# PEER block on one core: all up products first, down sums held in PSUM, and 128 tokens by gathered rows

**Trace summary.** One profiled execution on the slowest core, in us unless ns is written; L12 is line 12 of the kernel. 1 busy time (PEld: TensorE's weight loads), 2 busy tenths in 40 slices (PEclk: granted clock), 3 DMA queues, 4 the chain that ended last, 5 costly groups with the idle time before them and its releaser, 6 DMA issues.

```text
span 2233.8 us, 28542 instructions
## 1 busy us (share of the span) xinstructions
PE 2107.9 (94%) x9494; PEld 1656.4 (74%) x9494; DVE 1288.3 (58%) x2522; ACT 756.6 (34%) x1053; POOL 462.5 (21%) x255
## 2 busy tenths in 40 slices
PE   1999997989999999999999998999999999999996
PEld 1455555655887888888888886777778888888885
DVE  4205555325029778788688564444547666666664
ACT  1123355423333443443443452222323323232231
POOL 1003215300334234234234332211210000000000
PEclk9989996579999999999999999999999999999998
DMA  8111114310223345345345454432346555555550
GB/s 308 64 68 46 46 68 151 114 57 19 85 90 137 126 145 221 135 160 198 137 178 190 167 221 138 137 98 94 117 131 218 188 191 197 196 191 193 196 174 38
DMA packets 160263, 314.20 MB, mean 141 GB/s; under 512 B 9584, under 2 KB 75152, under 8 KB 158016
## 3 DMA queue, kind: packets, MB, share of 16 engines
q1 hardware_dynamic: 158960, 309.37, 39.8%
q0 software_dynamic: 1232, 3.94, 0.5%
HBM read 252.45 MB, written 60.82 MB: 140 GB/s over the span
## 4 chain that ended last, share of the span: by engine, by line
PE 82%; issue 6%; DVE 5%; ACT 3%; POOL 2%; DMA 2%; SPq 0%; DVEq 0%; POOLq 0%; ACTq 0%
PE bank L1623 10%; PE bank L1624 10%; PE bank L1625 10%; PE bank L1523 9%; PE bank L1525 9%; PE bank L1524 9%; PE bank L1311 6%; PE bank L1606 4%; PE bank L1305 4%; POOL ulo L530 2%; PE bank L1332 2%; PE bank L1432 1%; PE bank L1544 1%; PE bank L1454 1%; PE bank L1465 1%
## 5 line engine op out<-in xcount | busy, mean ns | idle before, releaser
L530 POOL TENSOR_TENSOR ulo<-uraw,uhi 128x1024 fp32r<-128x1024 f32 x144 | 357.9, 2486 | 839.4 <-ACT uhi L690 839.4
L1523 PE MATMUL bank<-hhi,uhi 128*128 128x512 f32 x1136 | 448.3, 395 | 2.3 <-POOL ulo L530 2.0
L1524 PE MATMUL bank<-hlo,uhi 128*128 128x512 f32 x1136 | 442.8, 390 | 0.0
L1525 PE MATMUL bank<-hhi,ulo 128*128 128x512 f32 x1136 | 442.8, 390 | 0.0
L1623 PE MATMUL bank<-vhi,ahi 128*128 128x512 f32 x1024 | 400.5, 391 | 18.0 <-DVE alo L1215 18.0
L1625 PE MATMUL bank<-vhi,alo 128*128 128x512 f32 x1024 | 399.3, 390 | 0.0
L1624 PE MATMUL bank<-vlo,ahi 128*128 128x512 f32 x1024 | 399.2, 390 | 0.0
L1221 DVE TENSOR_TENSOR h2T<-h2T,bank 128x512 f32<-128x512 f32 x256 | 175.1, 685 | 284.5 <-PE bank L1625 284.5
L1523 PEld LDWEIGHTS bank<-hhi,uhi 128*128 128x128 f32 x1136 | 213.8, 188 | 47.1 <-issue 3.6
L1525 PEld LDWEIGHTS bank<-hhi,ulo 128*128 128x128 f32 x1136 | 213.5, 188 | 45.1
L1524 PEld LDWEIGHTS bank<-hlo,uhi 128*128 128x128 f32 x1136 | 213.8, 188 | 42.5
(11 more groups left out here) (241 smaller groups left out, 2193.5 us busy)
## 6 DMA issues: line engine op xcount, KB each, us to landing
uraw<-u_t SPq DMA_DIRECT2D x128, 512.0 KB, 3.5
vraw<-v_in SPq DMA_DIRECT2D x128, 512.0 KB, 3.7
gate_map<-stage SPq DMA_DIRECT2D x16, 2048.0 KB, 8.9
gmap<-gate_map SPq DMA_DIRECT2D x64, 512.0 KB, 5.1
gelus<-h2T SPq DMA_DIRECT2D x96, 256.0 KB, 2.3
gel<-gelus SPq DMA_DIRECT2D x96, 256.0 KB, 4.8
wring<-w_ada SPq DMA_DIRECT2D x9, 2048.0 KB, 7.6
wring<-w_in SPq DMA_DIRECT2D x7, 2048.0 KB, 8.9
```

What stands on the lines that cost most here:

```text
L530: nc.gpsimd.tensor_tensor(ulo[:, par], uraw[:, par], uhi[:, par].bitcast(F32), ALU.subtract).then_inc(ulo_ready, 1)
L1523: mm(b[:], uhi[:, par, c], hhi[:, c], start=c == 0, stop=False)
L1524: mm(b[:], uhi[:, par, c], hlo[:, c], start=False, stop=False)
L1525: ins = mm(b[:], ulo[:, par, c], hhi[:, c], start=False, stop=c == KD - 1)
```

**Starting point.**

| what | value |
|---|---|
| median of three runs | 2229.93 us (2229.77 to 2230.72) |
| profiled execution, span of the core | 2233.8 us |
| TensorE matmul busy | 2107.9 us, 94% of the span |
| VectorE, ScalarE, GpSimd busy | 1288.3, 756.6, 462.5 us |
| last matmul record starts | 2213.5 us |
| DMA bytes | 314.2 MB, 39.8% of 16 engines' span on SP's queue |

**Task.**

```python
# _peer, cut: 8 heads x top 16 = 128 slots a token
scores = einsum('thpd,hpnd->thpn', q, sub_keys); s_top, i_top = top_k(scores, 16)
best, pos = top_k(s_top[0] + s_top[1], 16); idx = i_top[0] * 128 + i_top[1]
gate = softmax(best)
a    = einsum('td,ted->te', x, u[idx])          # up
act  = gate * gelu(a)
out  = einsum('te,ted->td', act, v[idx])        # down
x    = x + gate_f * rmsnorm(out)
```

**Modification.** The maps part of the plan runs for the first three token tiles only (`DT = 3`). The last token tile (`ST = 3`) is routed as before, but gets no one-hots and no gate map. All 128 expert ups run before any down product and all their gelus are spilled. While the last ups run, first loads (`prefetch`) and first splits (`prepare`) of the down part are issued. The down part works on 384 tokens: 6 blocks a tile, each block accumulating over all 128 tiles in its own PSUM bank (2 to 7), with no sum in SBUF. gel and gmap come in groups of four tiles, double-buffered; v, av and their parts are rings of four.

For the last 128 tokens GpSimd issues, for each of the 128 slots, an indirect DMA that gathers one row of v (4 KB) to each token's partition, and one that gathers that slot's gelu (4 bytes to each partition) from the spilled gelus. VectorE multiplies and adds the rows into two alternating sums. The end treats one token tile at a time, reading PSUM.

```diff
-    for tt in range(NT):
+    for tt in range(DT):
...
-            ups = 4 if half == 0 else 8 if tt < NT - 1 else 0
+            ups = 4 if half == 0 else 8
...
+    plan += [("up", n, 16), ("exp", ST), ("up", n + 16, 12), ("prefetch",)]
+    n += 28
+    N_UP = HP + NK
+    LAST = 4
+    plan += [("up", n, N_UP - LAST - 8 - n), ("prepare",), ("up", N_UP - LAST - 8, 8), ("last", N_UP - LAST)]
+    NG = NK // RING
...
@@ SP @@
+            def load_weights(g, par):
+                sp.dma_start(gmap[:, par].rearrange("p c i t -> p c (i t)"),
+                             gate_map[0:HC, :, bass.ds(g * RING, RING)].rearrange("c j i t -> j c (i t)")
+                             ).then_inc(gmap_loaded[par], 16)
+                sp.dma_start(gel[:, par], gelus[bass.ds(g * RING, RING), :, 0:TD].rearrange("a e t -> e a t")
+                             ).then_inc(gel_loaded[par], 16)
...
+                elif what == "prefetch":
+                    sp.wait_ge(routed, 1)
+                    sp.wait_ge(map_stored, 32 * HC)
+                    for k in range(RING):
+                        load_v(k, k)
+                    for par in range(2):
+                        sp.wait_ge(spilled[par], 16 * RING)
+                    for g in range(2):
+                        load_weights(g, g)
...
+            def load_group(g, par):
+                sp.wait_ge(av_ready, g * RING - RING)
+                load_weights(g, par)
+            def load_tiles(g):
+                for k in range(RING):
+                    sp.wait_ge(vlo_ready, g * RING + (k - RING + 1))
+                    load_v(g * RING + k, k)
@@ GpSimd @@
+            def gather_v(s):
+                if s >= RING:
+                    pool.wait_ge(slot_added, s - RING + 1)
+                pool.indirect_dma_start(out=vg[:, s % RING], out_offset=None, in_=v_in,
+                                        in_offset=bass.IndirectOffsetOnAxis(ap=expert[:, s:s + 1], axis=0)
+                                        ).then_inc(v_gathered[s % RING], 16)
+            def gather_gelu(s):
+                pool.indirect_dma_start(out=slot_gelu[:, s:s + 1], out_offset=None,
+                                        in_=gelus.rearrange("n e (t o) -> (n e t) o", o=1),
+                                        in_offset=bass.IndirectOffsetOnAxis(ap=element[:, s:s + 1], axis=0)
+                                        ).then_inc(gelu_gathered[s // GATHER], 16)
+            for s in range(RING):
+                gather_v(s)
+            for par in range(2):
+                pool.wait_ge(spilled[par], NK * 8)
+            for s in range(GATHER):
+                gather_gelu(s)
+            for s in range(RING, SLOTS):
+                gather_v(s)
+                if s + GATHER - RING < SLOTS:
+                    gather_gelu(s + GATHER - RING)
@@ ScalarE @@
+            def later(g):
+                for k in range(RING):
+                    act.wait_ge(tile_done, g * RING + (k - RING + 1))
+                    split_v(g, k)
+                    split_a(g, k)
+            def final_sums(tt, src, order):
+                for half in range(2):
+                    nc.scalar.activation(vraw[:, half, 0:W], src(half), ACT.Square,
+                                         accum_out=ysum[:, tt, half:half + 1]).then_inc(ysum_ready, 1)
+                act.wait_ge(ysum_ready, 3 * order + 3)
+                nc.scalar.activation(stat[:, 0, 1, tt:tt + 1], stat[:, 0, 0, tt:tt + 1], ACT.Sqrt, bias=eps[:],
+                                     scale=1.0 / D).then_inc(yroot_ready, 1)
@@ VectorE @@
+            def add_slot(s):
...
+                dve.wait_ge(v_gathered[s % RING], (s // RING + 1) * 16)
+                if s < 2:
+                    ins = nc.vector.tensor_scalar(ys[:, s], vg[:, s % RING], slot_w[:, s:s + 1], None, ALU.mult)
+                else:
+                    dve.wait_ge(slot_added, s - 1)
+                    ins = nc.vector.scalar_tensor_tensor(ys[:, s % 2], vg[:, s % RING], slot_w[:, s:s + 1],
+                                                         ys[:, s % 2], ALU.mult, ALU.add)
+            for n in range(RING, NK):
+                weigh(n)
+                low_v(n)
+                due = max(0, -(-(n - 8) * SLOTS // (NK - 10)))
+                while added < min(due, SLOTS):
+                    add_slot(added)
+                    added += 1
+                dve.wait_ge(tile_done, n - RING + 1)
+                low_a(n)
+            def finish_tile(tt, src, order):
...
+                link(nc.vector.reciprocal(stat[:, 0, 2, tt:tt + 1], stat[:, 0, 1, tt:tt + 1]))
...
+                for half in range(2):
+                    cols = slice(half * W, (half + 1) * W)
+                    ins = nc.vector.scalar_tensor_tensor(ys[:, 1, cols], src(half), stat[:, 0, 2, tt:tt + 1],
+                                                         gate_f[:, cols], ALU.mult, ALU.mult)
+                link(ins)
+                nc.vector.tensor_tensor(x[:, tt], x[:, tt], ys[:, 1], ALU.add).then_inc(out_ready, 1)
@@ TensorE @@
+            def down(g, k, first=False, last=False):
+                pe.wait_ge(vlo_ready, g * RING + (k + 1))
+                pe.wait_ge(alo_ready, g * RING + (k + 1))
+                for tt in range(DT):
+                    ts = slice(tt * P, (tt + 1) * P)
+                    for half in range(2):
+                        b = bank[Y_BANKS[2 * tt + half]]
+                        ds = slice(half * W, (half + 1) * W)
+                        mm(b[:], ahi[:, k, ts], vhi[:, k, ds], start=first, stop=False)
+                        mm(b[:], ahi[:, k, ts], vlo[:, k, ds], start=False, stop=False)
+                        ins = mm(b[:], alo[:, k, ts], vhi[:, k, ds], start=False, stop=last)
+                    if last:
+                        ins.then_inc(y_full, 1)
+                if not last:
+                    ins.then_inc(tile_done, 1)
```

More of the change, by code:

```diff
@@ L60, in hybrid_block @@
             n += 2 * (HALF // STEP)
-            ups = 4 if half == 0 else 8 if tt < NT - 1 else 0
[L63 to L73, removed]
+            ups = 4 if half == 0 else 8
+            for part, count in ((0, 2), (1, ups - 2)):
+                plan += [("store", 2 * tt + half, part), ("up", n, count)]
+                n += count
+    plan += [("up", n, 16), ("exp", ST), ("up", n + 16, 12), ("prefetch",)]
[4 more added lines that the diff above has]
+    NG = NK // RING
     with ExitStack() as ctx:
@@ L457, in _ @@
[L457 to L476, removed]
+                    sp.dma_start(gate_map[c, :, tiles], stage[:, tiles]).then_inc(map_stored, 16)
+                elif what == "prefetch":
[7 more added lines that the diff above has]
+                        load_weights(g, g)
+                elif what == "last":
+                    n0, = at
+                    for n in range(n0, N_UP):
+                        store_gelu(n, n % 2)
@@ new lines, in _ @@
+            for par in range(2):
+                sp.wait_ge(spilled[par], NK * 8)
+            def load_group(g, par):
[5 more added lines that the diff above has]
+                    load_v(g * RING + k, k)
+            load_tiles(1)
+            with sp.Fori(1, NG // 2) as i:
+                for par in range(2):
+                    load_group(i * 2 + par, par)
+                    load_tiles(i * 2 + par)
@@ L477, in _ @@
+            for order, tt in enumerate([ST, *range(DT)]):
+                sp.wait_ge(out_ready, order + 1)
+                sp.dma_start(out[tt * P:(tt + 1) * P, :], x[:, tt, :]).then_inc(stored, 16)
             sp.wait_ge(stored, 16 * NT)
@@ L758, in _ @@
                                 gelu_spilled(i * 2 + (n0 + par), par)
[L759 to L777, removed]
@@ L780, in _ @@
[L780 to L791, removed]
@@ L792, in _ @@
[L792 to L801, removed]
-            with act.Fori(0, ND // 2) as i:
-                second_only(i * 2 + NF, 1)
-                second_only(i * 2 + (NF + 1), 0)
@@ L806, in _ @@
-            act.wait_ge(y_done, 8 * (NF + ND) + len(Y_BANKS))
-            roots(0, range(NT), acc, vraw)
+                elif what == "prepare":
+                    for n in range(RING):
+                        split_v(0, n)
+                    for n in range(RING):
+                        split_a(0, n)
+                elif what == "last":
+                    for n in range(at[0], N_UP):
+                        gelu_spilled(n, n % 2, last=n + 2 >= N_UP)
+            def later(g):
[3 more added lines that the diff above has]
+                    split_a(g, k)
@@ L1187, in _ @@
                             ins.then_inc(onehot_ready, 1)
-                    if half == 0 and tt + 1 < NT:
+                    if half == 0:
                         take_scores(tt + 1)
-            dve.wait_ge(onehot_ready, S // QUAD)
-            dve.sem_inc(routed, 1)
-            for par in range(2):
-                dve.wait_ge(spilled[par], SPILLED * 8)
-            dve.wait_ge(s_full, NT * (HP // 4))
```

(20 more changed lines are left out.)

244 lines of the change are left out of this document (103 added, 141 removed).

**Outcome.** New time over old: 0.934, so faster.

The changed kernel takes 2085.76 us (median of 4 runs, 2081.22 to 2088.23) against 2230.32 us before, a ratio of 0.934 (95% interval 0.9322 to 0.9358). That is faster, as forecast, and inside the range of 1992 to 2105, but 70 us above the 2016 us of the prediction and above the 2040 where its own bounds end. The profiled execution spans 2085.0 us.

The account below looks back on a forecast made before the run. TensorE's matmul count was taken to bound the kernel from 660 us to the last matmul. 2233.8 - 224.8 removed + 5 prefetch + 14 DMA - 8 end = 2020.0 us profiled, 2016 as a median; range 1992 to 2105.

Parts of the forecast that it names:

- the forecast's own bounds: Whole kernel: 1997 us (no DMA excess, no stalls) to 2040 us; chance 0.68, no drag included.
- The 174.1 us of down products: Down products of the last 128 tokens: 128 tiles x 6 matmuls x 0.2266 us removed, all on the path.
- the 29.8 us of maps: Maps of the last token tile: a quarter of 119.4 us is removed.
- the 18.0 us of waits: TensorE's waits in the fused part go, since ups and downs no longer alternate.
- DMA excess: Down part: DMA 0.12 us a tile slower than TensorE over 118 tiles, adding 14 us; ends 0 and 26.
- the prefetch: Before the down part: prefetch burst and prepare's ScalarE copies together add 5 us; ends 0 and 15.
- the end: After the last matmul: single token tiles finish in 12 us, 8 less than before.
- 4.2 us a tile: Down part: DMA time per tile, taken near the upper end of 3.6 to 4.3, against TensorE's 4.08.
- the cost of an indirect DMA was fixed at 1.2 us: GpSimd in the down part: 1.2 us taken per indirect DMA, between 0.53 and 2.40, so hidden.
- the 1.88: GpSimd in the down part: with two indirect DMAs a slot, each is hidden up to 1.88 us.
- the first rival: Down part: GpSimd's issue becomes the pace above 1.88 us each, about 100 us more, up to 2116; chance 0.18.
- the second one: Down part: gathers hold VectorE, 6.34 us a tile, up to 2269 us, slower than before; chance 0.12.

Follow-up runs that it names:

- run 3: The changed kernel without any gathers or slot sums, a constant standing in for the last 128 tokens' expert output: 2010.22 us.
- run 4: The changed kernel with the prefetch cut into six pieces, two ups apart: 2072.29 us.
- run 8: The changed kernel with gelu gathers up to 28 slots ahead, three VectorE instructions as scalar_tensor_tensor and the prefetch in six pieces: 2035.62 us.
- run 10: The changed kernel with gelu gathers up to 28 slots ahead, the slot sum in PSUM and the prefetch in six pieces: 2004.85 us.
- run 2: The changed kernel without the 128 gelu gathers, the last 128 tokens' weights taken from the gates alone: 2012.14 us.
- run 9: Run 1 with the slot sum held in PSUM banks 0 and 1, in halves of 512 columns, instead of SBUF: 2016.07 us.
- run 1: The changed kernel with gelu gathers issued up to 28 slots ahead instead of 12: 2050.24 us.
- run 11: The changed kernel, gelus 12 slots ahead as there, with only the slot sum moved to PSUM: 2019.94 us.
- run 12: Control to run 11 on the changed kernel: the same two 512-column halves a slot and same waits, sum kept in SBUF: 2079.63 us.

**Why the prediction was right and where it was wrong.**

The direction was right, and of the 214 us forecast 145 were saved. That the measured time lies in the range is partly luck: it is above 2040 us, where the forecast's own bounds (chance 0.68) end, and the range reached it because it took in the cheaper part of a rival.

**Right: what is removed.** The 174.1 us of down products, the 29.8 us of maps and the 18.0 us of waits went; they show as a sum, not one by one. Without a drag in the down part (run 3) the kernel takes 2010 us; the forecast's sum without DMA excess was 2002, and the 8 us between them are the size of the prefetch's error below.

**Right: the end.** 12 us after the last matmul began, as worked out from singly treated token tiles.

**Mis-sized: the prefetch.** I took 5 us and said that the late u load would be the cost. Spreading it gave 11 to 13 us (runs 4, 8 and 10), within the ends 0 to 15. What was late was not the load but the store of a gelu behind the burst, whose buffer the next gelu needed. Of what SP issues right behind the prefetch I had counted only the load; the store in the same queue has a much shorter slack.

**Wrong: the DMA excess of 14 us.** It is 0 in run 2, where the same rows are gathered, and in run 9, with all gathers, TensorE waits 5.1 us in the down part for any reason. My 4.2 us a tile came from a stage whose share of 0.58 seems to have held gaps inside transfers; at a share of 0.94 a tile of 4.08 us is served in 3.8 us of engine time. The lower part of my own bounds, 3.6 to 4.3, held.

**Wrong: the cost of an indirect DMA was fixed at 1.2 us.** This is the step that missed the number. The price was right where VectorE is idle: 0.94 us and 0.30 us to the next, 1.24 together. But the engine next to it was not asked. Beside a gapless VectorE an issue takes up to 2.97 us; the mean with its gap is 2.00, over the 1.88 that I had named as the limit. The excess over the limit is an estimated 0.12 x 252 = 30 us. The rest seems to be lateness that feeds itself: VectorE stands waiting for a batch, GpSimd waits 73.1 us for the row buffers that VectorE then does not free, and run 1's lead took 35 us of this away. So the first rival came true, to which I had given 0.18, by a mechanism that I had put into the second one with the roles exchanged: there the gathers hold VectorE, here VectorE holds the gathers. The row I judged it by showed VectorE unhurt beside direct DMA issues and says nothing on the indirect ones. The direct ones were not held either. They took 0.53 us there, and the same with VectorE idle (timeline of GpSimd before the change):

```profile
3.05 1.06 POOL L483 DMA_DIRECT2D gam<-hgrn_rows  x2
```

With the price now known, a rough sum shows the danger: all of a tile's 3.39 us of VectorE's work reads two operands of full width from SBUF, and the 0.69 us left have no room for the 2.17 issues of 0.94 us that a tile needs.

The Trainium skill (SBUF — State Buffer, Who interferes with whom) has a two-input VectorE instruction contend with a GpSimd instruction that reads SBUF, and whoever starts first gets the ports. The runs agree with the contention (runs 11 and 12, 60 us). Only GpSimd was seen to lose here: VectorE's difference stayed at 1.22 us. The page has the lock held for the whole instruction; in run 12 the last 0.94 us of an issue run beside a product-and-add with both inputs in SBUF, and that one takes its usual 1.41 us. So what the issue waits for seems not to be needed for these 0.94 us.

**What adds up.** Over the forecast's 2020 us the profiled execution has 65: about 60 in the down part and 5 before it. In the runs, the sum in PSUM takes 66 us off the changed kernel and the spread prefetch 13; together with the lead they took off 81, so the lead adds nothing that can be told.

**Left open.** Which part of an indirect DMA's issue has to wait, and why it can enter at some boundaries between VectorE's instructions and not at others, was not tried alone. In the changed kernel two issues begin at the same place of a tile, and VectorE has no gap beside either:

```profile
2040.41 1.01 POOL L557 DMA_INDIRECT vg<-v_in,h2T  x1 [2.26 <-DVE ys L1257]
2043.67 2.62 POOL L557 DMA_INDIRECT vg<-v_in,h2T  x1 [2.26 <-DVE ys L1257]
```

So a VectorE without gaps does not hold every issue. That what waits is the read of the row numbers is an inference; that the direct issues, which have no row numbers to read, were not held fits it.

**What to carry to other kernels.**

Before gathers are put beside another engine's work, ask what that engine reads while they are issued: an indirect DMA cost GpSimd 0.94 us alone and about three times that in stretches where VectorE read two SBUF operands without a gap. A running sum that can live in a free PSUM bank takes one of the operands away; here that was worth 66 us, against 35 for a better order of the issues. A large prefetch delays stores in the same queue too, so look for the shortest slack behind it, and cut it into pieces.

**What was not expected of the hardware.**

- Indirect DMAs of 128 rows: 0.94 us of GpSimd each when not held, the same for rows of 4 KB and of 4 bytes (minima of 0.938 and 0.940 us), then 0.30 us to the next; the longest of the changed kernel took 3.81 us.
- Holding a sum in PSUM makes the product-and-add of VectorE hardly slower (752 ns for 512 columns, 745 from SBUF) and lets more of the issues through (mean 1.33 us against 1.60).
- In run 2, 344 GB/s of mixed loads and gathered rows at a DMA share of 0.94, with no wait of TensorE.
- In the changed kernel a load of v lands 8.3 us after its issue (3.7 before); only ScalarE waits for it, 14.8 us in total.
